# Hybrid trunk step on one core: order of ScalarE's recurrence work, spread of the last turn's gate products, attention result split in four

**Profile.** One profiled execution on the slowest core, in us unless ns is written; L12 is line 12 of the kernel. 1 busy time (PEld: TensorE's weight loads), 2 busy tenths in 40 slices (PEclk: granted clock), 3 DMA queues, 4 the chain that ended last, 5 costly groups with the idle time before them and its releaser, 6 DMA issues.

```text
span 1233.2 us, 19783 instructions
## 1 busy us (share of the span) xinstructions
PE 1120.8 (91%) x7082; PEld 1029.5 (83%) x7082; DVE 901.2 (73%) x1253; ACT 680.3 (55%) x1039; POOL 260.3 (21%) x139
## 2 busy tenths in 40 slices
PE   5899999989998999969999999995999999999950
PEld 1598988989898989969999999994788888888840
DVE  5738696968777696756556655737799999999928
ACT  3645747566666657552222222435578777877814
POOL 0232221222122221223333333211011101110011
PEclk9999999999999999979999999996899999999985
DMA  9235412211121112114433325618799999999945
GB/s 370 80 112 169 135 39 78 69 54 62 64 81 56 61 54 77 57 42 154 146 136 136 136 102 210 236 35 329 265 361 423 410 423 402 416 413 422 372 136 204
DMA packets 54569, 232.17 MB, mean 188 GB/s; under 512 B 5328, under 2 KB 22000, under 8 KB 46064
## 3 DMA queue, kind: packets, MB, share of 16 engines
q1 hardware_dynamic: 50480, 216.79, 46.6%
q0 software_dynamic: 4032, 14.68, 3.1%
HBM read 210.45 MB, written 21.00 MB: 188 GB/s over the span
## 4 chain that ended last, share of the span: by engine, by line
PE 48%; DVE 4%; DMA 1%; ACT 1%; issue 1%; POOL 0%; DVEq 0%; POOLq 0%; SPq 0%; ACTq 0%
PE PS L927 24%; PE PS L704 20%; PE PS L919 1%; PE PS L802 1%; PE PS L844 1%; DMA hS<-h_rows,idxI 1%; PE PS L940 1%; DVE xo L1924 1%; DVE xo L1926 1%; DVE hrow L1757 0%; DMA G<-slot_rows,slotI 0%; DVE yo L1936 0%; POOL wLo L598 0%; DVE WgLo L1860 0%; PE PS L832 0%
## 5 line engine op out<-in xcount | busy, mean ns | idle before, releaser
L598 POOL TENSOR_TENSOR wLo<-wRaw,wHi 128x1024 fp32r<-128x1024 f32 x80 | 205.7, 2571 | 573.7 <-ACT wHi L1004 573.7
L704 PE MATMUL PS<-hHi,wHi 128*128 128x320 f32 x896 | 286.6, 320 | 6.2 <-issue 2.5
L704 PE MATMUL PS<-hLo,wHi 128*128 128x320 f32 x896 | 279.1, 311 | 0.0
L704 PE MATMUL PS<-hHi,wLo 128*128 128x320 f32 x896 | 278.8, 311 | 0.0
L704 PEld LDWEIGHTS PS<-hHi,wHi 128*128 128x128 f32 x896 | 171.4, 191 | 6.9 <-issue 6.7
L704 PEld LDWEIGHTS PS<-hLo,wHi 128*128 128x128 f32 x896 | 170.8, 191 | 0.0
L704 PEld LDWEIGHTS PS<-hHi,wLo 128*128 128x128 f32 x896 | 170.3, 190 | 0.0
L1581 DVE SCALAR_TENSOR_TENSOR acc<-adaL,csil,acc 128x512 f32<-128x512 f32 x112 | 104.5, 990 | 9.6 <-DMA adaL<-in_w_ada_late 9.1
L1004 ACT ACTIVATE wHi<-wRaw 128x1024 fp32r<-128x1024 f32 x80 | 84.0, 1050 | 46.7 <-PE PS L704 46.7
L1860 DVE TENSOR_TENSOR WgLo<-Wg,WgHi 128x2048 fp32r<-128x2048 f32 x34 | 76.4, 2287 | 14.3 <-ACT WgHi L1219 14.3
L1437 DVE TENSOR_TENSOR PtLo<-PS,PtHi 128x384 fp32r<-128x384 f32 (+1 forms) x80 | 39.9, 498 | 60.6 <-ACT PtHi L1040 60.3
(11 more groups left out here) (324 smaller groups left out, 2791.8 us busy)
## 6 DMA issues: line engine op xcount, KB each, us to landing
wRaw<-in_wtiles SPq DMA_DIRECT2D x80, 512.0 KB, 3.4
Wu<-in_experts SPq DMA_DIRECT2D x18, 2048.0 KB, 9.7
Wg<-in_experts SPq DMA_DIRECT2D x18, 2048.0 KB, 9.8
Wd<-in_experts SPq DMA_DIRECT2D x17, 2048.0 KB
adaL<-in_w_ada_late SPq DMA_DIRECT2D x32, 512.0 KB, 4.2
slot_rows<-Ys SPq DMA_DIRECT2D x18, 512.0 KB, 10.6
ada<-in_w_ada SPq DMA_DIRECT2D x8, 1024.0 KB, 17.9
slot_rows<-tab SPq DMA_DIRECT2D x10, 512.0 KB, 6.6
```

The costliest lines, as they stand in the source:

```text
L598: nc.gpsimd.tensor_tensor(wLo[b][:], wRaw[b][:], wHi[b][:].bitcast(F32), ALU.subtract).then_inc(w_lo, 1)
L704: r = mm(PS[:, bank, 0:HALF], w[:, k, :], x[:, k, cols], start=(k == 0 and w is wHi[b] and x is xh), stop=(k == KT - 1 and w is wLo[b]))
```

**Old kernel.**

| | before |
|---|---|
| median of three runs | 1238.8 us |
| profiled execution, its own time | 1235.06 us |
| its span | 1233.2 us |
| TensorE busy | 1120.8 us (91%) |
| VectorE busy | 901.2 us (73%) |
| ScalarE busy | 680.3 us (55%) |
| GpSimd busy | 260.3 us (21%) |
| granted TensorE clock, mean | 0.955 |

**Task.**

```python
p = h @ w_in                                   # x_rnn, gate_rnn, q, k, v, gates
u = conv_centred(x_rnn, conv_w, conv_b)
r = sigmoid(u_blocks @ w_a + b_a); i = sigmoid(u_blocks @ w_x + b_x)      # both directions
log_a = -LRU_C * softplus(-lam) * r
a = exp(log_a)
inp = sqrt(-expm1(2.0 * log_a)) * (i * u)
h = associative_scan(a, inp)
y_rnn = (h_f + h_b) * gelu(gate_rnn)
y_att = softmax(q k^T + bias) v                # neighbourhood or context attention
g_rnn, g_att = split(sigmoid(gates))
x = x + g1 * ((g_rnn * (y_rnn @ w_br_rnn) + g_att * (y_att @ w_br_att)) @ w_out)
...
x = x + g2 * moe_ffn(h, ...)
```

**Modification.** In step 0 ScalarE copies the high part of the recurrence weights before the root instead of behind it. It signals the end of the exponentials by an increment of its own, and VectorE waits for that one ahead of its first update and for the root only ahead of its second. In the ninth turn the gates' 16 quarter-size pieces (half the depth of a half tile) are dealt over steps 0 to 13 by `SPREAD`, with the high parts of the weight tiles made in the steps `HIGH_AT`. The attention result is split into high and low part in four pieces instead of two, signalled one by one, and the first attention product of the merge waits piece by piece; the weight tile of that product has its high part made before these pieces.

```diff
+SPREAD = (2, 1, 2, 1, 1, 1, 1, 1, 1, 1, 1, 1, 1, 1, 0)
+HIGH_AT = (0, 3, 7, 11)
...
+    def quarters(s):
+        return range(sum(SPREAD[:s]), sum(SPREAD[:s + 1]))
...
# TensorE
-        def tile_half(n, b, h, bank, xh, xl, made=None):
-            if h == 0:
+        def tile_half(n, b, h, bank, xh, xl, made=None, k0=0, k1=KT):
+            if h == 0 and k0 == 0:
                 pe.wait_ge(w_lo, n + 1)
...
-            for k in range(KT):
+            for k in range(k0, k1):
                 if made is not None:
-                    pe.wait_ge(made, h * KT + k + 1)
+                    pe.wait_ge(*made(k))
...
-            r.then_inc(half_mm, 1)
+            if k1 == KT:
+                r.then_inc(half_mm, 1)
...
-                if project or s < 8:
+                for piece in () if project else quarters(s):
+                    h, part = piece // 2, piece % 2
+                    if part == 0:
+                        pe.wait_ge(half_ev, 10 * i + h - 1)
+                    tile_half(5 * i + h // 2, (q + h // 2) % 2, h % 2, h % 2, hHi, hLo, None, part * KT // 2,
+                              (part + 1) * KT // 2)
+                if project:
                     wait(pe, half_ev, 10 * i + s - 1)
...
         def merge(j, n, gates=True):
             for c, (xh, xl) in enumerate(((yrHi, yrLo), (yaHi, yaLo))):
                 for h in range(2):
+                    first = isinstance(j, int) and j == 0
                     if h == 0:
-                        pe.wait_ge(ylo_ok, c + 1)
+                        if not (first and c):
+                            pe.wait_ge(ylo_ok, 1 + c * KT // 2)
...
-                    tile_half(n + c, c, h, 4 + 2 * c + h, xh, xl)
+                    tile_half(n + c, c, h, 4 + 2 * c + h, xh, xl,
+                              (lambda k: (ylo_ok, 2 + k // 2)) if first and c and h == 0 else None)
...
# ScalarE
-                if s % 2 == 0 and (project or s < 8):
-                    c = s // 2
+                if s % 2 == 0 if project else s in HIGH_AT:
+                    c = s // 2 if project else HIGH_AT.index(s)
                     cur[0] = 5 * m + (5 * q + c + 1) // 2 + 1
                     high(5 * i + c + 1, (q + c + 1) % 2)
...
-                if s == 0 and not first:
-                    wait(act, yr_ok, i - 1)
-                    seq.last()
-                    A(sq2[:], t2[:], ACT.Sqrt).then_inc(lru_sq, 1)
-                    act.wait_ge(half_ev, 10 * i)
-                    A(g2[:], gx[:], ACT.Square).then_inc(gate_sq, 1)
                 if s == 0 and project:
...
                     A(lwHi[:], pk[:, 0:4 * P], ACT.Copy).then_inc(lw_hi, 1)
+                if s == 0 and not first:
+                    seq.last()
+                    act.sem_inc(lru_sq, 1)
+                    wait(act, yr_ok, i - 1)
+                    A(sq2[:], t2[:], ACT.Sqrt).then_inc(lru_sq, 1)
+                    act.wait_ge(half_ev, 10 * i)
+                    A(g2[:], gx[:], ACT.Square).then_inc(gate_sq, 1)
...
-                elif s < 8:
-                    if s == 0:
+                for piece in () if project else quarters(s):
+                    h = piece // 2
+                    if piece % 2 == 0:
+                        continue
+                    if h == 0:
                         act.wait_ge(qk_mm, 2 * BLOCKS * (KT - 1))
-                    act.wait_ge(half_mm, 10 * i + s + 1)
-                    A(tg[s // 2][:, s % 2 * HALF:(s % 2 + 1) * HALF], PS[:, s % 2, 0:HALF], ACT.Tanh, scale=0.5) \
+                    act.wait_ge(half_mm, 10 * i + h + 1)
+                    A(tg[h // 2][:, h % 2 * HALF:(h % 2 + 1) * HALF], PS[:, h % 2, 0:HALF], ACT.Tanh, scale=0.5) \
                         .then_inc(half_ev, 1)
...
-        for k in range(0, KT, 4):
-            A(yaHi[:, k:k + 4, :], ya[:, k:k + 4, :], ACT.Copy).then_inc(yhi_ok, 1)
+        high(N1 + 5, 1)
+        for k in range(0, KT, 2):
+            A(yaHi[:, k:k + 2, :], ya[:, k:k + 2, :], ACT.Copy).then_inc(yhi_ok, 1)
...
# VectorE
                     if s == 0:
-                        dve.wait_ge(lru_sq, i)
+                        dve.wait_ge(lru_sq, 2 * i - 1)
                         st(v.scalar_tensor_tensor(a2[:], a2[:], 1.0, t2[:], ALU.add, ALU.mult))
                         seq.last()
+                        dve.wait_ge(lru_sq, 2 * i)
                         st(v.scalar_tensor_tensor(sq2[:], a2[:], -2.0, sq2[:], ALU.add, ALU.mult))
...
-        for k in range(0, KT, 4):
-            dve.wait_ge(yhi_ok, KT + k // 4 + 1)
-            x = v.tensor_tensor(yaLo[:, k:k + 4, :], ya[:, k:k + 4, :], yaHi[:, k:k + 4, :].bitcast(F32), ALU.subtract)
-        x.then_inc(ylo_ok, 1)
+        for k in range(0, KT, 2):
+            dve.wait_ge(yhi_ok, KT + k // 2 + 1)
+            v.tensor_tensor(yaLo[:, k:k + 2, :], ya[:, k:k + 2, :], yaHi[:, k:k + 2, :].bitcast(F32), ALU.subtract) \
+                .then_inc(ylo_ok, 1)
```

More of the change, by code:

```diff
@@ L710, in iteration @@
             for s in range(10 if project else 15):
-                if project or s < 8:
+                for piece in () if project else quarters(s):
[5 more added lines that the diff above has]
+                if project:
                     wait(pe, half_ev, 10 * i + s - 1)
-                    if project and 4 <= s < 8:
+                    if 4 <= s < 8:
                         pe.wait_ge(qk_lo, 4 * i + s - 3)
                     tile_half(5 * i + s // 2, (q + s // 2) % 2, s % 2, s % 2, hHi, hLo,
-                              made=hl_ok if isinstance(i, int) and i == 0 and s < 2 else None)
+                              made=(lambda k: (hl_ok, s * KT + k + 1)) if isinstance(i, int) and i == 0 and s < 2 else None)
                 if 6 <= s < 10 and project:
@@ L1153, in _ @@
         act.wait_ge(kv_out, 32 * KT)
-        for k in range(0, KT, 4):
-            A(yaHi[:, k:k + 4, :], ya[:, k:k + 4, :], ACT.Copy).then_inc(yhi_ok, 1)
+        high(N1 + 5, 1)
+        for k in range(0, KT, 2):
+            A(yaHi[:, k:k + 2, :], ya[:, k:k + 2, :], ACT.Copy).then_inc(yhi_ok, 1)
         def merge(j, r, n, n_half, gates=True):
             for c in range(4 if gates else 2):
-                cur[0] = n_half + (c + 1) // 2 + 1
-                high(n + c + 1, (c + 1) % 2)
+                if c or not (isinstance(j, int) and j == 0):
+                    cur[0] = n_half + (c + 1) // 2 + 1
+                    high(n + c + 1, (c + 1) % 2)
                 for h in range(2):
```

**Forecast.** TensorE was taken to set the projection loop's time. Savings of 16 us (waits), 3 us (low clock) and 7 us (last turn, pieces and earlier weights) summed to 26 us, giving 1213 us, range 1203 to 1225.

**Effect.** New time over old: 0.9737, so faster.

The kernel with the change takes 1206.74 us (median of four runs, 1198.53 to 1211.32) against 1239.14 us for the kernel before in the same session: a ratio of 0.9737, 95% interval 0.9707 to 0.9768, so 32.4 us less (28.7 to 36.3). The profiled execution took 1207.59 us.

The account below looks back on a forecast made before the run.

Parts of the forecast that it names:

- 19 us had been summed up: Step 0's two parts: 16 us of waits in six turns plus 3 us for matmuls at the low clock.
- The copy and the signal close the gap: Six turns, second step: last update starts at about 432.1 instead of 434.84, removing TensorE's wait, 2.7 us less a turn.
- 16 us for the waits of six turns: Turns multiplying by the values at their second step: 2.7 us less TensorE wait each, 16 us for six.
- 3 us for the low clock: Matmuls that ran at the low clock behind some of the six turns' gaps: 3 us added to the saving.
- 7 us for spread and pieces: Last turn and merge: gates spread into later steps, four pieces and earlier weights included, save 7 us.
- VectorE limits the early steps: Last turn: VectorE, busy 23.11 of the first 29 us, limits how much the early steps shrink.
- The way to slower, late steps lengthened by the gate work: Last turn: matmuls lengthen the late three-engine chain while VectorE holds early steps; 1244 us, chance of slower 0.02.

**Why the prediction was right, and where its sizes were off.**

The forecast was 1213 us, range 1203 to 1225; measured were 1206.7 us, 32.4 us less than before where 26 had been summed up. The main cause is the order of ScalarE's and VectorE's work in step 0. With these two parts alone (weights' copy ahead of the root, exponentials signalled apart) the kernel took 1211.5 us against 1236.2, by their ratio 23.6 us less (15.3 to 31.9), and TensorE's wait in each of six turns fell from 2.7 to 3.3 us to 0.2 to 0.7 us. For these parts 19 us had been summed up, which lies in that interval too; that they gave more is read from the trace, where the second to eighth turn took 22.7 us less.

- **The copy and the signal close the gap: right.** It was said that the weights' low part and the first update would run beside the table load and the root, the last update starting at the root's end, 2.7 us less a turn. The last update begins 0.37 us behind the root's end (417.47, the root ends at 417.10), and TensorE waits 0.25 us instead of 2.69. Both parts are needed: the copy moved alone left a wait of 1.46 us and gave 12.7 us (4.0 to 21.5), the signal alone gave nothing (1.0022, interval 1.0001 to 1.0043). VectorE takes its work in order, and as long as it stands at the weights' low part (4.56 us with the signal alone, 4.55 before) an earlier signal behind that is of no use.
- **16 us for the waits of six turns: close.** They sum to 17.2 us before and to 2.4 us with the two parts alone, 14.8 us less.
- **3 us for the low clock: too small, about 6.** Before, a stretch of matmuls behind five of the seven waits of 2.46 to 3.30 us in the second to eighth turn ran at half the rate (granted clock 0.52 in 3 us behind one of them, nearly all at the 1.2 GHz level); with the two parts alone none did. The Trainium skill's page "TensorE: Matmul & The Clock Gate", Part 1, says that the gate follows how busy the engine has lately been, and the traces agree so far: no low stretch follows the waits of 1.46 us that the copy alone left. The length of a wait alone does not decide it, as two waits of 2.69 us before were followed by the full clock.
- **Left out: the second turn.** The sum took the six turns with a product by the values in step 1. The second turn has none, but a wait of 2.46 us there, which ended 0.1 us behind VectorE's low part of the queries, fell to 0.57 us as well. The trace names no releaser for it; that low part stands behind the same updates.
- **7 us for spread and pieces: near the measured 8.4 (4.9 to 12.0), but not as the plain sum it was taken for.** Spread alone gave 0.3% (none to 0.6%), pieces alone nothing. From the ninth turn's root to its last attention copy the spread took 54.2 us to 49.1. But the time until the first attention product stayed at 11.0 us, since TensorE then waited 2.82 us for that product's weight tile. With the tile's high part made earlier and the four pieces this stretch is 8.0 us.
- **VectorE limits the early steps: half right.** In the ninth turn's second step TensorE waits 2.52 us after the change, 0.94 before, since only half the gate work stands there and TensorE arrives earlier. The wait ends at nearly the same place: 4.69 us behind the root's start, 4.87 before. ScalarE sets its end now, with two table loads around the root and the square:

```profile
466.71 1.28 ACT L1094 ACT_TABLE_LOAD   x1
468.00 1.28 ACT L1094 ACTIVATE sq<-t 128x1288 f32<-128x1288 f32 x1
...
469.93 1.28 ACT L1158 ACT_TABLE_LOAD   x1
471.23 0.44 ACT L1158 ACTIVATE tg<-PS 128x320 f32<-128x320 f32 x1
471.56 0.48 ACT L1056 ACTIVATE PtHi<-PS 128x384 fp32r<-128x384 f32 x1
...
472.08 0.56 DVE L1459 TENSOR_TENSOR PtLo<-PS,PtHi 128x384 fp32r<-128x384 f32 x1 [1.02 <-ACT PtHi L1056]
...
472.69 0.39 PE L779 MATMUL PS<-PtHi,VHi 128*128 128x256 f32 x1 [2.52 <-DVE PtLo L1459]
```

These are rows of the changed kernel's timeline: ScalarE, VectorE, TensorE. VectorE is idle for 1.02 us ahead of the low part. The wait of the kernel before, whose root started at 486.43:

```profile
491.30 0.39 PE L766 MATMUL PS<-PtHi,VHi 128*128 128x256 f32 x1 [0.94 <-DVE PtLo L1437]
```

- **The way to slower, late steps lengthened by the gate work: it did not happen.** The granted clock from the ninth turn's root to its last attention copy rose from 0.92 to 1.00 with the whole change, and the stretch fell from 54.2 to 47.4 us.

**What to carry to other kernels.**

Where an engine works in order, look at what stands at the head of its queue when it is idle: an earlier signal for the second instruction is worth nothing until the first is released, and then it can be worth as much again (0 alone, 11 us behind the moved copy). When idle time in one stretch is filled, check what the sped-up engine asks for next; spreading the gate work paid in full only with the next weight prepared earlier. And price a wait of TensorE with the matmuls behind it that run at the low clock: here 6 us beside 15 us of waits.

**What the runs showed of the hardware that was not expected.**

- **VectorE's subtraction is held by GpSimd's.** The weights' low part took 0.69 us before and 1.48 us after the change. After it, it starts at 414.55 us, while GpSimd's low part of a weight tile runs from 412.89 to 415.48, and it ends 0.55 us behind that; before, GpSimd had ended at 430.41 and it started at 432.70. The Trainium skill's page "SBUF — State Buffer", section "SBUF: two separate sides", says that GpSimd and a VectorE operation with two SBUF inputs exclude each other for a whole instruction; the trace agrees. By the timeline it is what leaves the last update 0.37 us behind the root's end: the first update starts only when the low part is done and takes 1.49 us. The held time is shown as busy time. It repeats: in the second to eighth turn of the three traces with the copy moved, this low part took 1.22 to 1.89 us and ended 0.54 to 0.56 us behind GpSimd's each time, and in the ninth turn, with the whole change, the first update took 3.69 us beside GpSimd's, 1.50 before.
- **Halving these waits took the clock loss behind them away.** Of the seven waits of 2.46 to 3.30 us between the second and the ninth turn of the kernel before, five were followed by matmuls at the low level; of the waits of 1.46 to 2.05 us that the moved copy alone left there for the probabilities' low part, none.
- **A wait of 2.6 to 3.0 us without a named releaser stands ahead of one half tile in five of the eight traces.** It ends at 357.47 us with the whole change, at 363.12 with the moved copy alone, at 372.34 with the signal alone, at 373.84 with the four pieces alone and at 261.92 with spread and pieces; behind the second turn there is none in the traces of the kernel before, of both parts in step 0 alone and of the spread alone. The program runs the third to eighth turn as a loop of two turns a pass, and each of the five stands at the first half tile of a pass, where ScalarE has such a wait of 2.3 to 2.8 us too. With the whole change:

```profile
356.29 0.49 ACT L1056 ACTIVATE PtHi<-PS 128x384 fp32r<-128x384 f32 x1 [2.76 <-issue]
...
357.47 0.41 PE L710 MATMUL PS<-hHi,wHi 128*128 128x320 f32 x1 [2.67 <-issue]
```

In all five the wait for the probabilities' low part is missing later in the same turn. So in the trace of the signal alone the stretch from the second to the ninth turn is as long as before all the same (390.9 us). With the whole change little was left to replace: there the stretch is 3.4 us longer than with both parts alone (371.6 against 368.2), 3.3 of it in the two turns on either side of that wait. What causes the wait was not tried.
